# Order of weight splits, state reads and state loads in a fused HGRN2 / GLA trunk

**Trace summary.** One profiled execution on the slowest core, in us unless ns is written; L12 is line 12 of the kernel. 1 busy time (PEld: TensorE's weight loads), 2 busy tenths in 40 slices (PEclk: granted clock), 3 DMA queues, 4 the chain that ended last, 5 costly groups with the idle time before them and its releaser, 6 DMA issues.

```text
span 3153.0 us, 66484 instructions
## 1 busy us (share of the span) xinstructions
PE 3064.8 (97%) x26988; PEld 2862.9 (91%) x26988; DVE 1753.9 (56%) x2470; ACT 1304.3 (41%) x1702; POOL 311.7 (10%) x290
## 2 busy tenths in 40 slices
PE   6899999999999999999999899999999999999998
PEld 3689999988799999999999889987989999999998
DVE  2377777675744444444445666665575454454446
ACT  1355555553443333333333544544354343343433
POOL 0022222220300000000001301110130000000000
PEclk7999999999999999999999999999999999999999
DMA  9988877888777676776775765675445555555552
GB/s 348 327 297 261 257 251 254 257 286 291 249 259 234 209 254 213 230 241 205 242 241 190 244 230 164 196 233 180 147 137 165 167 168 164 165 167 168 165 164 77
DMA packets 541641, 685.67 MB, mean 217 GB/s; under 512 B 22225, under 2 KB 469257, under 8 KB 541065
## 3 DMA queue, kind: packets, MB, share of 16 engines
q1 hardware_dynamic: 484402, 625.43, 60.8%
q10 hardware_dynamic: 56960, 56.21, 5.4%
HBM read 650.88 MB, written 30.67 MB: 216 GB/s over the span
## 4 chain that ended last, share of the span: by engine, by line
PE 92%; DVE 3%; DMA 3%; ACT 1%; issue 0%; POOL 0%; SPq 0%; ACTq 0%; DVEq 0%; POOLq 0%
PE main L543 27%; PE main L545 26%; PE main L544 26%; PE bank L555 4%; DMA raw<-in_w_ada 2%; PE bank L679 1%; DMA raw<-in_hg_w_in 1%; PE bank L1126 1%; DVE z L2319 0%; DVE z L2323 0%; PE bank L1111 0%; PE bank L573 0%; PE bank L1097 0%; DVE w_lo L1832 0%; DVE a_lo L2353 0%
## 5 line engine op out<-in xcount | busy, mean ns | idle before, releaser
L1832 DVE TENSOR_TENSOR w_lo<-raw,w_hi 128x1024 fp32r<-128x1024 f32 x804 | 994.6, 1239 | 1179.8 <-ACT w_hi L1248 1177.1
L1248 ACT ACTIVATE w_hi<-raw 128x1024 fp32r<-128x1024 f32 x804 | 849.9, 1059 | 1521.2 <-PE main L545 1433.2
L543 PE MATMUL main<-a_hi,w_hi 128*128 128x288 f32 x4272 | 1297.5, 304 | 27.6 <-DVE a_lo L2353 15.4
L545 PE MATMUL main<-a_hi,w_lo 128*128 128x288 f32 x4272 | 1266.2, 296 | 0.0
L544 PE MATMUL main<-a_lo,w_hi 128*128 128x288 f32 x4272 | 1265.2, 296 | 0.0
L543 PEld LDWEIGHTS main<-a_hi,w_hi 128*128 128x128 f32 x4272 | 808.5, 189 | 71.3 <-issue 37.7
L544 PEld LDWEIGHTS main<-a_lo,w_hi 128*128 128x128 f32 x4272 | 808.1, 189 | 4.3 <-issue 1.7
L545 PEld LDWEIGHTS main<-a_hi,w_lo 128*128 128x128 f32 x4272 | 808.1, 189 | 0.0
L543 PE MATMUL main<-act_hi,w_hi 128*128 128x288 f32 x2048 | 606.8, 296 | 0.0
L545 PE MATMUL main<-act_hi,w_lo 128*128 128x288 f32 x2048 | 605.4, 296 | 0.0
L544 PE MATMUL main<-act_lo,w_hi 128*128 128x288 f32 x2048 | 602.3, 294 | 0.0
(11 more groups left out here) (317 smaller groups left out, 2014.5 us busy)
## 6 DMA issues: line engine op xcount, KB each, us to landing
raw<-in_w_ada SPq DMA_DIRECT2D x384, 512.0 KB, 6.5
raw<-in_w_up SPq DMA_DIRECT2D x256, 512.0 KB, 3.8
raw<-in_w_down SPq DMA_DIRECT2D x256, 512.0 KB, 3.4
raw<-in_hg_w_in SPq DMA_DIRECT2D x128, 512.0 KB, 6.6
raw<-in_gla_w_in SPq DMA_DIRECT2D x100, 512.0 KB, 3.9
raw<-in_hg_w_out SPq DMA_DIRECT2D x32, 512.0 KB, 7.5
gl_s<-in_state_gla ACTq DMA_DIRECT2D x32, 512.0 KB, 5.2
out_new_gla_sample<-gl_s ACTq DMA_DIRECT2D x32, 512.0 KB, 4.6
```

The costliest lines, as they stand in the source:

```text
L543: mm(out, hi, x_hi[:, kb, :], start=kb == 0, stop=False)
L545: last = mm(out, lo, x_hi[:, kb, :], start=False, stop=kb == KB - 1)
L1248: F(w_hi[:, st.split_slot(g)].rearrange("p k n -> p (k n)"), raw[:, slot, :], ACT.Copy).then_inc(hi_ready, 1)
L1832: V.tensor_tensor(w_lo[:, s].rearrange("p k n -> p (k n)"), raw[:, slot, :], w_hi[:, s].rearrange("p k n -> p (k n)").bitcast(F32), ALU.su ...
```

**Old kernel.**

| | before |
|---|---|
| median of 3 executions | 3151.77 us (3151.3 to 3154.81) |
| the profiled execution | 3154.81 us, span 3153.0 us |
| TensorE busy | 3064.8 us (97%) |
| VectorE busy | 1753.9 us (56%) |
| ScalarE busy | 1304.3 us (41%) |
| GpSimd busy | 311.7 us (10%) |
| chain that ended last | TensorE 92%, VectorE 3%, DMA 3%, ScalarE 1% |
| mean granted clock of TensorE | 0.985 |

**Reference program.**

```python
def trunk(x, c, ...):
    for l in range(DEPTH):                       # DEPTH = 2, D_MODEL = 2048
        sh1, sc1, g1, sh2, sc2, g2 = split(silu(c) @ w_ada[l] + b_ada[l])
        h = x * (1.0 + sc1) + sh1
        if l % 2 == 0:
            y, s = hgrn2_mixer(h, ...)           # h @ w_in, 16 heads, state 128 x 128
        else:
            y, s = gla_mixer(h, ...)             # h @ w_in, 4 heads, state 256 x 512
        x = layer_norm(ALPHA * x + (1.0 + g1) * y, ln_w[l, 0], ln_b[l, 0])
        h = x * (1.0 + sc2) + sh2
        y = jnp.square(jax.nn.relu(h @ w_up[l])) @ w_down[l]
        x = layer_norm(ALPHA * x + (1.0 + g2) * y, ln_w[l, 1], ln_b[l, 1])

def gated_linear_recurrence(q, k, v, log_f, s0): # S_t = diag(exp(log_f_t)) S_(t-1) + k_t v_t^T
    ...                                          # o_t = S_t^T q_t; o and the last S are returned
```

**Patch.** Four orders change; no operation is added or taken away.

- VectorE, HGRN2 iterations, steps 10 and 11, and GLA iterations, steps 11 and 12: the split of the tile three ahead now stands before the mixer's step, as in all other steps; it stood behind it.
- ScalarE and VectorE, LayerNorm ahead of the low-rank gate product and GLA (`LOW`): the casts and splits of the next weight tiles are placed between the pieces of h; they stood behind all of them. The other LayerNorms keep their order.
- TensorE, GLA: the read-out of the sample states 4 and 5 moves from step 4 to step 3 (that of states 2 and 3 stays at step 1, that of 6 and 7 at step 5).
- ScalarE, GLA: the loads of the next head's first four states move from steps 5 to 8 to steps 4 to 7.

```diff
--- before.py
+++ after.py
@@ -1166,8 +1166,8 @@
         def gl_step(n, s, own, prev):
             pn = n - 1
             if prev:
-                if s in (1, 4, 5):
-                    gl_read_out(pn, 1 if s == 1 else s - 2)
+                if s in (1, 3, 5):
+                    gl_read_out(pn, (s + 1) // 2)
                 if s <= 6:
                     gl_sample(pn, s + 1)
                 if s == 0:
@@ -1633,18 +1633,14 @@
             h_piece(i, e, 1)
             cast(casts, 0, 3)
             h_piece(i, e, 2)
-            if casts is LOW:
-
-                h_piece(i, e, 3)
-                h_piece(i, e, 4)
-                for g in range(4, 7):
-                    cast(LOW, 0, g)
-                return
             cast(casts, 0, 4)
             h_piece(i, e, 3)
             cast(casts, 0, 5)
-            cast(casts, 0, 6)
+            if casts is not LOW:
+                cast(casts, 0, 6)
             h_piece(i, e, 4)
+            if casts is LOW:
+                cast(casts, 0, 6)
 
         def mlp(st, e, n, with_ada, last_n=False):
 
@@ -1708,10 +1704,8 @@
                     silu_exp(G, 2 * pn + 2, gl["g"][:, 2:4, :])
                 if s <= 7:
                     gl_store(pn, s)
-                    if s < 4:
-                        gl_load(pn, s + 4)
-                if own and 5 <= s <= 8:
-                    gl_load(n, s - 5)
+                    if s < 4 or own:
+                        gl_load(*((pn, s + 4) if s < 4 else (n, s - 4)))
                 if s == 5:
                     act.wait_ge(G["or_done"], pn + 1)
                     F(gl_os, b7[:, :], ACT.Copy).then_inc(G["or_read"], 1)
@@ -2133,10 +2127,6 @@
 
         def hg_iteration(n, last_n=False):
             for s in range(16):
-                if s in (10, 11):
-                    hg_step(n, s, True, True)
-                    split(HG, n, s + AHEAD)
-                    continue
                 split(HG, n, s + AHEAD)
                 hg_step(n, s, True, True)
                 if last_n and s == 14:
@@ -2363,21 +2353,16 @@
             split(splits, 0, 3)
             low(2)
             piece(3)
-            if splits is LOW:
-                shift(12, 16)
-                low(3)
-                piece(4)
-                low(4)
-                for g in range(4, 7):
-                    split(LOW, 0, g)
-                return
             split(splits, 0, 4)
             shift(12, 16)
             low(3)
             piece(4)
             split(splits, 0, 5)
-            split(splits, 0, 6)
+            if splits is not LOW:
+                split(splits, 0, 6)
             low(4)
+            if splits is LOW:
+                split(splits, 0, 6)
 
         def mlp(st, e, n, layer, with_ada, last_n=False):
             opening = isinstance(n, int) and n == 0
@@ -2529,10 +2514,6 @@
 
         def gl_iteration(n, prev):
             for s in range(24):
-                if s in (11, 12):
-                    gl_step(n, s, True, prev)
-                    split(GLA, n, s + AHEAD)
-                    continue
                 split(GLA, n, s + AHEAD)
                 gl_step(n, s, True, prev)
             silu_lin(G, 2 * n + 2, gl["g"][:, 2:4, :], panel(GLA, 5))
```

**Effect.** Run time went up by 0.59%.

The changed kernel takes 3171.97 us (median; 3167.95 to 3172.95) against 3151.89 us: the ratio is 1.0059, 95% interval 1.0042 to 1.0077, so 13 to 24 us slower, a change of 0.6%. The forecast was 3163 us with a range to 3169 us: the direction was right, the size was too small.

A forecast was written before the change was run, and what follows sets the result against it. The prediction took TensorE to set the pace where the change acts. It added 7.7 us (HGRN2), 3.3 us (GLA) and 0.5 us (LayerNorm), 11.5 us on 3151.8, and predicted 3163 us, range 3156 to 3169 us.

The forecast's parts named there:

- no idle time was left in an HGRN2 iteration: HGRN2 iteration: TensorE is busy for all 73.50 of 73.50 us, so any wait put into its stream adds to the end.
- in HGRN2 the split delays the read of level 1: HGRN2 steps 10 and 11: a split ahead of VectorE's read makes TensorE wait about 1.1 us in 7 iterations, 7.7 us.
- in GLA the same costs 1.1 us in 3 iterations: GLA steps 11 and 12: one split ahead of the level 0 read costs about 1.1 us per iteration, 3.3 us in all.
- the LayerNorm ahead of GLA loses 0.5 us by VectorE's split: LayerNorm ahead of GLA: a split and the shift of z delay a_lo by a few tenths, twice; 0.5 us, an estimate.
- the earlier read-out finds its states loaded in the steady iterations: GLA state reads and loads moved by a step: data in time in steady iterations; tail counted zero, give or take 1 us.

**Why the forecast had the direction right and the size too small.**

The measured outcome is 20.1 us more by the medians (13 to 24 us), and four delays make it up: a weight split ahead of a score read on VectorE in HGRN2, the same in GLA, a cast ahead of its load in the LayerNorm, and a state read-out ahead of its load in GLA. Each comes from an engine that keeps its program order. With VectorE's order alone changed in HGRN2 and GLA the kernel was slower by a ratio of 1.0029, with the LayerNorm's casts and splits alone by 1.0016, with the state read-outs and loads alone by 1.0012; together 1.0057, against 1.0059 for the whole change. The main cause is VectorE's order, about half of the loss: one more weight split ahead of the read that TensorE's next scores wait for. In the trace with it alone changed it cost 5.0 us over 7 HGRN2 iterations and 3.4 us in GLA. The forecast of 11.5 us gave this cause 11.0 us and nearly nothing to the other two; it missed by these two, whose loads had not landed. The traced stages of the changed kernel hold 15.3 us of the 20.1; the rest is inside the interval and was not located.

*That no idle time was left in an HGRN2 iteration, so that a wait adds to the end: right.* TensorE was busy 73.50 of 73.50 us; after, 73.58 of 74.20 us.

*That in HGRN2 the split delays the read of level 1, which has 0.15 us to spare, and that TensorE then waits 1.1 us ahead of level 2: right that a split ahead of a read with little to spare reaches TensorE, wrong in the place and too much in the size.* An iteration grew by 0.7 us, so 4.8 to 5.0 us instead of 7.7 us. The wait falls one level earlier: the split now ahead of step 10 already delays the read of level 0, which had 0.28 us to spare. The read before ended at 298.73 us and TensorE started level 1 at 299.01 us:

```profile
298.43 0.30 DVE L2005 COPY_PREDICATED hg_near<-masks,bank 128x128 f32<-128x128 uint8 x1
...
299.01 0.29 PE L580 MATMUL bank<-hg_x 128*32 128x32 f32 x6
```

After the change TensorE waits for this read:

```profile
296.05 0.30 DVE L1999 COPY_PREDICATED hg_near<-masks,bank 128x128 f32<-128x128 uint8 x1
...
296.50 0.29 PE L580 MATMUL bank<-hg_x 128*32 128x32 f32 x7 [0.55 <-DVE hg_near L1999]
```

Ahead of level 2 there is no further wait, as TensorE itself is late by then. As for the size, the forecast moved the split through VectorE's list with all other durations kept. They did not keep. VectorE before, from step 10 to the level products of step 11:

```profile
295.33 1.12 DVE L2087 SCALAR_TENSOR_TENSOR hg_s<-hg_s,hg_dec,bank 128x128 f32<-128x128 f32 x4
296.38 0.82 DVE L1976 TENSOR_TENSOR hg_x<-hg_x,hg_k 128x288 f32<-128x288 f32 x1
297.12 0.93 DVE L1976 TENSOR_TENSOR hg_x<-hg_x,hg_q 128x288 f32<-128x288 f32 x1
...
299.77 1.12 DVE L2087 SCALAR_TENSOR_TENSOR hg_s<-hg_s,hg_dec,bank 128x128 f32<-128x128 f32 x4
300.80 0.92 DVE L1976 TENSOR_TENSOR hg_x<-hg_x,hg_k 128x288 f32<-128x288 f32 x1
301.65 0.45 DVE L1976 TENSOR_TENSOR hg_x<-hg_x,hg_q 128x288 f32<-128x288 f32 x1
```

After (TensorE's matmuls of the same tile start 3.13 us earlier in this trace, so add 3.13 to compare):

```profile
292.21 1.23 DVE L1826 TENSOR_TENSOR w_lo<-raw,w_hi 128x1024 fp32r<-128x1024 f32 x1
293.35 1.11 DVE L2081 SCALAR_TENSOR_TENSOR hg_s<-hg_s,hg_dec,bank 128x128 f32<-128x128 f32 x4
294.38 0.91 DVE L1970 TENSOR_TENSOR hg_x<-hg_x,hg_k 128x288 f32<-128x288 f32 x1
295.22 0.45 DVE L1970 TENSOR_TENSOR hg_x<-hg_x,hg_q 128x288 f32<-128x288 f32 x1
...
296.25 1.67 DVE L1826 TENSOR_TENSOR w_lo<-raw,w_hi 128x1024 fp32r<-128x1024 f32 x1
297.84 1.11 DVE L2081 SCALAR_TENSOR_TENSOR hg_s<-hg_s,hg_dec,bank 128x128 f32<-128x128 f32 x4
298.88 0.45 DVE L1970 TENSOR_TENSOR hg_x<-hg_x,hg_k 128x288 f32<-128x288 f32 x1
299.25 0.45 DVE L1970 TENSOR_TENSOR hg_x<-hg_x,hg_q 128x288 f32<-128x288 f32 x1
```

The state update of step 10 comes at 293.35 + 3.13 = 296.48 us instead of 295.33: 1.15 us late, the split. But a level product, the same operation on the same 128 x 288 numbers, takes 0.45 us at one time and 0.93 us at another, and in the new order more of them take 0.45 us. The read of level 0 ends 0.75 us late and the read of level 1 0.71 us late, instead of 1.2 us. What varies is where GpSimd's additions fall. Before the change:

```profile
298.67 2.00 POOL L2577 TENSOR_TENSOR hg_suf<-hg_suf,hg_pre 128x288 f32<-128x288 f32 x1 [0.94 <-ACT hg_x L1362]
300.74 0.67 POOL L2579 TENSOR_TENSOR hg_pre<-hg_pre 128x288 f32<-128x288 f32 x1
```

After the change:

```profile
295.91 0.93 POOL L2558 TENSOR_TENSOR hg_suf<-hg_suf,hg_pre 128x288 f32<-128x288 f32 x1 [0.93 <-ACT hg_x L1362]
296.92 1.53 POOL L2560 TENSOR_TENSOR hg_pre<-hg_pre 128x288 f32<-128x288 f32 x1
```

After the change an addition is under way when the split starts, and the split grew to 1.67 us. Before, the addition at 300.74 us was under way when the product started at 300.80 us, and the product took 0.92 us; but the split at 298.64 us started 0.03 us ahead of an addition, and there the split took 1.22 us and the addition 2.00 us. The engine that starts second is the one that grows. This holds through all HGRN2 iterations of both traces (200 to 700 us): the 28 products of 128 x 288 that started with a GpSimd operation under way took 0.82 to 0.93 us, the 28 others 0.45 us. Before the change 21 were slow and 7 fast, after it 7 slow and 21 fast.

The Trainium skill, page "SBUF — State Buffer", section "SBUF: two separate sides", says that VectorE with two inputs in SBUF and a GpSimd operation that reads SBUF share one port pair, which whichever starts first holds as an exclusive lock for its whole instruction. By that rule an operation is stretched by the other engine's remaining time, and the traces agree in direction and roughly in size: the split at 296.25 us had 0.59 us of the addition ahead of it and took 1.67 against 1.22 us, 0.45 us more. GpSimd's additions were not taken away in any run, so this is read from what lies side by side, not shown by removal. It also fits what one more run did: with the order changed only in the second of the two steps, two splits next to each other took 3.10 us beside 1.98 + 1.53 us of GpSimd, and the iteration was 74.9 us, worse than the 74.2 us with both steps changed.

*That in GLA the same costs 1.1 us in 3 iterations, 3.3 us: right.* Alone it cost 3.4 us; TensorE's recorded waits are 3.2 us.

*That the LayerNorm ahead of GLA loses 0.5 us by VectorE's split: wrong, both in size and in cause.* It lost 3.4 us by itself, and 3.0 us with VectorE's order left as it was, so VectorE's splits are at most a small part (up to 1 us, an estimate: 0.4 us between these two, and ScalarE's wait for its load was 0.65 us shorter in the first). The forecast looked at VectorE's wait of 1.18 us ahead of one a_lo and never asked whether the tile to be cast on ScalarE had arrived. It also counted the shift of z as new at that place, where it stood before too. The chain of waits after the change (start us, us, what):

```profile
1741.72 1.50 DVE w_lo L1826
...
1743.24 0.33 SPq L463
1743.57 0.04 issue
1743.61 6.50 DMA raw<-in_gla_w_in
...
1750.13 0.02 ACT w_hi L1248
```

VectorE splits tile 3, which lets SyncE issue the load of the tile that stands first in the new order, and that load takes 6.50 us. The cast waits for it at the head of ScalarE's list, and the h behind it, whose z was ready at 1745.7 us, starts at 1751.09 us. Before, h stood in front and the load ran beside it. With ScalarE's first cast put a piece later than in the change, where its tile had landed, and VectorE's order and ScalarE's other casts left as before, the stage took 168.6 us against 168.8 us before: the loss lies in being early for a load, not in the cast.

In the changed kernel the stage lost 4.5 us, more than the 3.4 us of the casts and splits alone. The state load below accounts for 0.7 us. The rest goes with a longer wait, 7.51 us on ScalarE against 5.93 us, and with TensorE's clock: TensorE waited 6.6 us, to 1755.98 us, and the granted clock was 0.50, the 1.2 GHz level, from 1752.9 to 1760.9 us, 24 to 32 us behind the start of the stage, where before the change it was 1.00 for the first half of these 8 us. TensorE's busy time in the stage grew from 158.8 to 160.2 us. How the rest divides between the two was not tested.

*That the earlier read-out finds its states loaded in the steady iterations, and costs nothing: wrong.* By themselves the read-outs and loads cost 2.4 us in the traced stages. In the first such iteration ScalarE issues the loads of states 4 and 5, the second at 1862.24 us, and TensorE reaches the read-out too soon:

```profile
1857.76 0.40 ACTq L1681 DMA_DIRECT2D gl_s<-in_state_gla  x1
...
1862.24 0.44 ACTq L1681 DMA_DIRECT2D gl_s<-in_state_gla  x1
```

TensorE at that read-out:

```profile
1870.55 1.07 PE L1111 MATMUL bank<-gl_s,gl_suf 128*32 128x512 f32 x8 [0.64 <-DMA gl_s<-in_state_gla]
```

From the issue of the second load to its use are 8.3 us, where the page before gives 5.2 us as the median landing and the page after 6.3 us. The forecast put this term at nothing and gave no reason. Before the change the same read-out started 11.2 us behind that issue (1856.52 to 1867.76 us): a whole step of TensorE, 3.8 us, had been the reserve, and the change spent it.

**What to carry to other kernels.**

When an operation moves ahead of others in an in-order engine's list, ask two things of the trace: how much time the reader behind it has to spare (here 0.15 to 0.28 us, so 0.7 to 1.1 us of a 1.2 us split was lost each time), and whether the data that it waits for, above all a transfer, has landed at its new place. A wait at the head of a list holds everything behind it, so put a cast or a read one item behind the landing of its load, by the slowest landing seen, not the median. Where two engines' operations stretch each other, a duration read in one order is not the duration in the next, and the error can go either way.

**What the hardware showed beyond the forecast.**

- The same VectorE product of 128 x 288 fp32 numbers took 0.45 us or up to 0.93 us, and a split of 128 x 1024 took 1.22 us or 1.67 us, the longer ones each time with a GpSimd operation under way when they started. Where the split started first, GpSimd's addition of 128 x 288 was the long one, 2.00 us.
- A 512 KB load of states had a median landing of 5.2 us before and 6.3 us after, and one needed 8.2 us with a store and further loads issued around it.
- The mark of the first state read-out lay between 185.4 and 193.2 us in the profiled runs, though nothing ahead of it was changed.
